# Branch-A LayerNorm as a background task of the gated branch projections, and buffer reuse tracked by address range

### Which function is being tuned?

```python
xn = rmsnorm(x, norm_mix[l])
a_in, a_gate, g_u, g_v, c_b, c_c, c_h, p_in, gate_logits = jnp.split(xn @ w_in[l], split_points, axis=-1)
a, st = causal_dwconv(a_in * jax.nn.sigmoid(a_gate), past_conf[l], conf_dw[l])      # 31 taps, 512 channels
br_a = jax.nn.silu(layernorm(a, conf_ln_g[l], conf_ln_b[l])) @ w_branch[l, 0]
u = jax.nn.gelu(g_u)
v = layernorm(jax.nn.gelu(g_v), gmlp_ln_g[l], gmlp_ln_b[l])
br_b = chunk_spatial_gate(u, v, gmlp_ws[l], gmlp_b[l]) @ w_branch[l, 1]
z, st = causal_dwconv(c_c * c_h, past_sconv[l], sconv_dw[l])                        # 3 taps
br_c = (c_b * z) @ w_branch[l, 2]
pm, st = multiscale_pool(p_in, past_pool[l], start_pos)
...
br_d = pm @ w_branch[l, 3]
g = jax.nn.sigmoid(gate_logits).reshape(B, T, N_BRANCH, D_MODEL)
merged = g[:, :, 0] * br_a + g[:, :, 1] * br_b + g[:, :, 2] * br_c + g[:, :, 3] * br_d
x = x + merged @ w_o[l]
...
```

### What does the change do?

Three things change. Every buffer of the shared area is entered with its address range, and `phase_switch` makes a new buffer wait only for the users of those buffers whose range it overlaps. The C/D chunks 2 and 3 now pump 5 taps at each of four places instead of 16 and 0, and the LayerNorm of branch A, which stood between these chunks behind a `drain()`, becomes a generator behind the convolution in the background list with its scratch in the convolution's input buffers. The gated products take the branches in the order B, C, D, A, pump 4 steps after each chunk of 128 channels, and drain what is left before the first unit that reads branch A.

```diff
@@ -175,35 +175,61 @@
+    REG = {}
+
+    def areg(key, off, n):
+        REG[key] = (off, off + n)
+        return off
+
...
-    S2 = fv(am.f(4 * 640), 4 * 640).rearrange("p (c t) -> p c t", c=4)
-    GLUB = [fv(am.f(1086), 1086) for _ in range(2)]
-    PBUF = fv(am.f(831), 831)
+    _o = am.f(4 * 640)
+    S2 = fv(_o, 4 * 640).rearrange("p (c t) -> p c t", c=4)
+    for i_ in range(4):
+        areg("S2_%d" % i_, _o + 640 * i_, 640)
+    GLUB = [fv(areg("GLUB%d" % i_, am.f(1086), 1086), 1086) for i_ in range(2)]
+    PBUF = fv(areg("PBUF", am.f(831), 831), 831)
...
     m1_end = am.p
+    LNA_SQ = [bv(REG["GLUB0"][0], 640), bv(REG["GLUB0"][0] + 320, 640)]
+    LNA_T = fv(REG["GLUB1"][0], 640)
...
     MIXK = ["MIX%d" % i for i in range(16)]
-
-    def phase_switch(new_keys, old_keys):
+    ALL_ARENA_KEYS = ARENA_KEYS_M1 + ARENA_KEYS_M2 + ARENA_KEYS_FFN + MIXK
+
+    def phase_switch(new_keys, old_keys=None):
         flush()
-        best = {}
-        for k in list(old_keys) + list(new_keys):
-            for o in tr.wr.get(k, []) + list(tr.acc.get(k, {}).values()):
-                sid = o.dma if o.dma else o.eng
-                if sid not in best or o.pos > best[sid].pos:
-                    best[sid] = o
-        for k in new_keys:
-            tr.wr[k] = list(best.values())
-            tr.acc[k] = dict(best)
+        upd = {}
+        for nk in new_keys:
+            lo, hi = REG[nk]
+            best = {}
+            for k in ALL_ARENA_KEYS:
+                klo, khi = REG[k]
+                if klo < hi and lo < khi:
+                    for o in tr.wr.get(k, []) + list(tr.acc.get(k, {}).values()):
+                        sid = o.dma if o.dma else o.eng
+                        if sid not in best or o.pos > best[sid].pos:
+                            best[sid] = o
+            upd[nk] = best
+        for nk, best in upd.items():
+            tr.wr[nk] = list(best.values())
+            tr.acc[nk] = dict(best)
 
     def ACT(out, in_, func, r, w, **kw):
         tr.op("act", lambda e: e.activation(out=out, in_=in_, func=func, **kw), r, w)
@@ -741,18 +774,46 @@
             branch_cd(1, False, 11)
             drain()
             branch_a_pair(1)
-            branch_cd(2, True, 16)
-            drain()
-            layernorm4(T, O_CLG + 4 * l, O_CLB + 4 * l, AF.Silu, lambda c: MIX[:, c, 0:T], lambda c: "MIX%d" % c)
-            branch_cd(3, False, 0)
+            branch_cd(2, True, 5)
+            branch_cd(3, False, 5)
+
+            def ln_a_gen(l=l):
+                gcol, bcol = O_CLG + 4 * l, O_CLB + 4 * l
+                g1, g2 = next_ps(), next_ps()
+                for c in range(4):
+                    for (a_, b_) in tiles(T):
+                        MM(PSG[g1][:, a_:b_], ONESB, S2[:, c, a_:b_], c == 0, c == 3, ["S2_%d" % c], ["PS%d" % g1])
+                for c in range(4):
+                    sq, sk_ = LNA_SQ[c % 2], "GLUB0"
+                    ACT(sq[:, 0:T], S2[:, c, 0:T], AF.Square, ["S2_%d" % c], [sk_])
+                    for (a_, b_) in tiles(T):
+                        MM(PSG[g2][:, a_:b_], ONESB_H, sq[:, a_:b_], c == 0, c == 3, [sk_], ["PS%d" % g2])
+                ACT(MEAN[:, 0:T], PSG[g1][:, 0:T], AF.Copy, [], ["PS%d" % g1, "MEAN"])
+                TT(LNA_T[:, 0:T], MEAN[:, 0:T], MEAN[:, 0:T], ALU.mult, ["MEAN"], ["GLUB1"])
+                TT(LNA_T[:, 0:T], PSG[g2][:, 0:T], LNA_T[:, 0:T], ALU.subtract, [], ["PS%d" % g2, "GLUB1"])
+                yield
+                ACT(RSTD[:, 0:T], LNA_T[:, 0:T], AF.Sqrt, ["GLUB1"], ["RSTD"], bias=EPSB[:, 0:1], scale=1.0)
+                RECIP(RSTD[:, 0:T], RSTD[:, 0:T], [], ["RSTD"])
+                yield
+                for c in range(4):
+                    TT(S2[:, c, 0:T], S2[:, c, 0:T], MEAN[:, 0:T], ALU.subtract, ["MEAN"], ["S2_%d" % c])
+                    TT(S2[:, c, 0:T], S2[:, c, 0:T], RSTD[:, 0:T], ALU.mult, ["RSTD"], ["S2_%d" % c])
+                    ACT(MIX[:, c, 0:T], S2[:, c, 0:T], AF.Silu, ["S2_%d" % c], ["MIX%d" % c],
+                        scale=PRM[:, gcol + c:gcol + c + 1], bias=PRM[:, bcol + c:bcol + c + 1])
+                    yield
+            bg.append(ln_a_gen())
 
             phase_switch(ARENA_KEYS_M2, ARENA_KEYS_M1)
             units = []
             for mb in range(4):
-                for b in range(4):
+                for b in (1, 2, 3, 0):
                     units.append((mb, b))
             pend = None
-            for (mb, b) in units:
+            for ui, (mb, b) in enumerate(units):
+                oi = ui % 4
+                if ui == 3:
+                    drain()
+                    phase_switch(["MG%d" % m_ for m_ in range(16)])
                 wv, wk = wload([(w_in[l][:, GATES + b * 2048 + mb * 512:GATES + b * 2048 + (mb + 1) * 512], 16, 512)])
                 bi = cnt["brw"] % 3
                 cnt["brw"] += 1
@@ -773,17 +834,18 @@
                         for (a, b_) in tiles(T):
                             MM(PSG[gbr][:, a:b_], bw[:, kc, mi * 128:(mi + 1) * 128], MIX[:, b * 4 + kc, a:b_],
                                kc == 0, kc == 3, [bk, "MIX%d" % (b * 4 + kc)], ["PS%d" % gbr])
-                    if b == 0:
+                    if oi == 0:
                         TT(ACC[mi][:, 0:T], PSG[gbr][:, 0:T], SIG[si][:, 0:T], ALU.mult, ["SIG%d" % si],
                            ["PS%d" % gbr, "ACC%d" % mi])
                     else:
                         TT(PROD[:, 0:T], PSG[gbr][:, 0:T], SIG[si][:, 0:T], ALU.mult, ["SIG%d" % si],
                            ["PS%d" % gbr, "PROD"])
-                        if b < 3:
+                        if oi < 3:
                             TT(ACC[mi][:, 0:T], ACC[mi][:, 0:T], PROD[:, 0:T], ALU.add, ["PROD"], ["ACC%d" % mi])
                         else:
                             TT(MG[:, m, 0:T], ACC[mi][:, 0:T], PROD[:, 0:T], ALU.add, ["PROD", "ACC%d" % mi],
                                ["MG%d" % m])
+                    pump(4)
             def hsf_group(pc, l=l):
                 rows_in_multi([sf_in[l][0:2 * NS, (4 * pc + q) * 128:(4 * pc + q + 1) * 128] for q in range(4)],
                               2 * NS, [(HSF[:, 4 * pc + q, :, :], "HSF") for q in range(4)], 2)
```

More of the change, by code:

```diff
@@ L176, in build_nc @@
     ARENA = pm.p
+    REG = {}
+    def areg(key, off, n):
+        REG[key] = (off, off + n)
+        return off
     am = Mem(ARENA)
-    MIX = bv(am.f(8 * 640), 16 * 640).rearrange("p (c t) -> p c t", c=16)
+    _o = am.f(8 * 640)
+    MIX = bv(_o, 16 * 640).rearrange("p (c t) -> p c t", c=16)
+    for i_ in range(16):
+        areg("MIX%d" % i_, _o + 320 * i_, 320)
     after_mix = am.p
-    S2 = fv(am.f(4 * 640), 4 * 640).rearrange("p (c t) -> p c t", c=4)
-    GLUB = [fv(am.f(1086), 1086) for _ in range(2)]
@@ L183, in build_nc @@
-    PBUF = fv(am.f(831), 831)
-    SCBUF = PBUF[:, 0:642]
[L185 to L188, removed]
+    _o = am.f(4 * 640)
[4 more added lines that the diff above has]
+    PBUF = fv(areg("PBUF", am.f(831), 831), 831)
@@ L189, in build_nc @@
+    SCBUF = PBUF[:, 0:642]
+    PMB = [bv(areg("PMB%d" % i_, am.f(320), 320), 640) for i_ in range(2)]
+    TMPS = [fv(areg("TMP%d" % i_, am.f(832), 832), 832) for i_ in range(6)]
+    _vtb = am.f(640)
+    areg("VTB0", _vtb, 320)
+    areg("VTB1", _vtb + 320, 320)
+    VTB = [bv(_vtb, 640), bv(_vtb + 320, 640)]
+    STGM = fv(areg("STGM", am.f(510), 510), 510)
     m1_end = am.p
+    LNA_SQ = [bv(REG["GLUB0"][0], 640), bv(REG["GLUB0"][0] + 320, 640)]
+    LNA_T = fv(REG["GLUB1"][0], 640)
     am = Mem(after_mix)
-    MG = bv(am.f(8 * 640), 16 * 640).rearrange("p (c t) -> p c t", c=16)
@@ L192, in build_nc @@
[L192 to L195, removed]
+    _o = am.f(8 * 640)
+    MG = bv(_o, 16 * 640).rearrange("p (c t) -> p c t", c=16)
+    for i_ in range(16):
+        areg("MG%d" % i_, _o + 320 * i_, 320)
+    SIG = [fv(areg("SIG%d" % i_, am.f(640), 640), 640) for i_ in range(2)]
+    PROD = fv(areg("PROD", am.f(640), 640), 640)
@@ L196, in build_nc @@
+    ACC = [fv(areg("ACC%d" % i_, am.f(640), 640), 640) for i_ in range(4)]
+    BRW = [bv(areg("BRW%d" % i_, am.f(1024), 1024), 2048).rearrange("p (k n) -> p k n", k=4) for i_ in range(3)]
     m2_end = am.p
     am = Mem(ARENA)
[L198 to L206, removed]
+    HSF = fv(areg("HSF", am.f(88 * 32), 88 * 32), 88 * 32).rearrange("p (c s k) -> p c s k", c=88, s=16)
+    _o = am.f(4 * 640)
+    SGB = fv(_o, 4 * 640).rearrange("p (c t) -> p c t", c=4)
@@ new lines, in build_nc @@
+    for i_ in range(4):
+        areg("SGB%d" % i_, _o + 640 * i_, 640)
+    ACTB = bv(areg("ACTB", am.f(2 * 640), 2 * 640), 4 * 640).rearrange("p (c t) -> p c t", c=4)
+    HB = [fv(areg("HB%d" % i_, am.f(642), 642), 642) for i_ in range(2)]
+    CVB = [fv(areg("CVB%d" % i_, am.f(640), 640), 640) for i_ in range(2)]
+    FT = [fv(areg("FT%d" % i_, am.f(640), 640), 640) for i_ in range(2)]
+    STG = [fv(areg("STG%d" % i_, am.f(4 * 34), 4 * 34), 4 * 34).rearrange("p (c k) -> p c k", c=4) for i_ in range(2)]
@@ L207, in build_nc @@
```

(5 more changed lines are left out.)

### Where does the old version spend its time?

One profiled execution on the slowest core, in us unless ns is written; L12 is line 12 of the kernel. 1 busy time (PEld: TensorE's weight loads), 2 busy tenths in 40 slices (PEclk: granted clock), 3 DMA queues, 4 the chain that ended last, 5 costly groups with the idle time before them and its releaser, 6 DMA issues.

```text
span 5721.8 us, 90109 instructions; the slowest of 8 cores (5688.5 to 5721.8 us)
## 1 busy us (share of the span) xinstructions
PE 4739.6 (83%) x34088; PEld 2541.4 (44%) x34776; DVE 3001.8 (52%) x4673; ACT 1142.0 (20%) x2784; POOL 422.9 (7%) x408
## 2 busy tenths in 40 slices
PE   4659989999748998999764399899986449999997
PEld 2335545555424554555432145454443225544444
DVE  2662236666473224666526622377763652247776
ACT  2111112121201112121220111133232111123223
POOL 1100000000100000000100010000011000000000
PEclk8879989999879998999877699999997779989998
DMA  7839866676937874776844199767795429866774
GB/s 106 71 48 137 121 93 98 109 126 109 90 45 100 125 116 77 130 123 112 143 59 45 20 150 134 112 118 123 120 130 63 56 40 150 126 109 116 122 130 95
DMA packets 710211, 585.89 MB, mean 102 GB/s; under 512 B 275136, under 2 KB 676760, under 8 KB 709784
## 3 DMA queue, kind: packets, MB, share of 16 engines
q0 software_dynamic: 667968, 545.29, 66.2%
q1 hardware_dynamic: 41816, 34.80, 2.3%
HBM read 1108.73 MB, written 16.56 MB: 197 GB/s over the span
## 4 chain that ended last, share of the span: by engine, by line
PE 67%; DVE 15%; DMA 9%; issue 5%; ACT 3%; SPq 1%; DVEq 0%; POOL 0%; ACTq 0%; POOLq 0%
PE PS L257 66%; DVE AR L241 10%; DMA AR<-f_dn 5%; DVE AR L232 3%; ACT AR L229 3%; DVE AR L254 1%; PE PS L260 1%; DMA AR<-f_up 1%; DMA AR<-w_in 1%; DVE AR L236 1%; SPq L263 1%; DMA AR<-xw 1%; ACT L229 1%; DVEq L86 0%; DVE AR L248 0%
## 5 line engine op out<-in xcount | busy, mean ns | idle before, releaser
L257 PE MATMUL PS<-AR 128*128 128x512 bf16 (+2 forms) x33208 | 4598.1, 298 | 674.8 <-DVE AR L241 265.2
L257 PEld LDWEIGHTS PS<-AR 128*128 128x128 bf16 x33896 | 2426.4, 100 | 2829.1 <-issue 941.3
L232 DVE TENSOR_TENSOR AR<-PS,AR 128x640 f32<-128x640 f32 (+4 forms) x1144 | 850.0, 753 | 1356.6 <-PE PS L257 1316.4
L241 DVE SCALAR_TENSOR_TENSOR AR<-AR 128x640 f32<-128x640 f32 (+6 forms) x2056 | 1315.4, 646 | 202.0 <-DVE AR L241 5.1
L229 ACT ACTIVATE AR<-PS 128x640 f32<-128x640 f32 (+11 forms) x1167 | 598.8, 516 | 3561.6 <-PE PS L257 3029.0
L229 ACT ACTIVATE AR<-AR 128x2 f32<-128x2 f32 (+8 forms) x1554 | 515.0, 348 | 758.1 <-PE PS L257 356.3
L232 DVE TENSOR_TENSOR AR<-AR 128x576 bf16<-128x576 f32 (+13 forms) x552 | 416.3, 757 | 386.6 <-ACT AR L229 275.2
L236 DVE TENSOR_SCALAR AR<-AR 128x512 f32<-128x512 f32 (+1 forms) x576 | 275.6, 478 | 430.7 <-ACT AR L229 404.4
L260 PE MATMUL PS<-AR 128*128 128x128 f32 (+6 forms) x880 | 166.0, 330 | 302.8 <-ACT AR L229 101.8
L263 POOL DMA_DIRECT2D AR<-w_in x192 | 220.4, 1159 | 2064.1 <-PE PS L257 1879.3
L260 PEld LDWEIGHTS PS<-AR 128*128 128x128 f32 (+6 forms) x880 | 115.8, 164 | 346.4 <-issue 338.5
(11 more groups left out here) (4 smaller groups left out, 0.4 us busy)
## 6 DMA issues: line engine op xcount, KB each, us to landing
AR<-f_up POOLq DMA_DIRECT2D x88, 2048.0 KB, 17.0
AR<-w_in POOLq DMA_DIRECT2D x64, 2048.0 KB, 20.1
AR<-f_dn POOLq DMA_DIRECT2D x44, 2048.0 KB, 24.6
AR<-w_in POOLq DMA_DIRECT2D x128, 512.0 KB, 13.7
AR<-w_br POOLq DMA_DIRECT2D x64, 512.0 KB, 21.4
AR<-w_o POOLq DMA_DIRECT2D x16, 2048.0 KB, 15.9
AR<-xw SPq DMA_DIRECT2D x36, 256.0 KB, 12.4
y<-AR SPq DMA_DIRECT2D x36, 256.0 KB, 2.6
```

Source lines behind the costliest of these rows:

```text
L232: tr.op(eng, lambda e: e.tensor_tensor(out=out, in0=in0, in1=in1, op=op), r, w)
L241: tr.op(eng, lambda e: e.scalar_tensor_tensor(out=out, in0=in0, scalar=scalar, in1=in1, op0=op0, op1=op1), r, w)
L257: tr.op("pe", lambda e: e.matmul(out, lhsT, rhs, start=start, stop=stop), r, w)
```

### What were the times without the change?

| | |
|---|---|
| time, median of 2 runs | 5829.23 us (5738.82 to 5919.64) |
| the profiled execution, its own time | 5723.35 us |
| its span on the slowest core | 5721.8 us |
| PE (TensorE) busy | 4739.6 us, 83% |
| DVE (VectorE) busy | 3001.8 us, 52% |
| ACT (ScalarE) busy | 1142.0 us, 20% |
| chain that ended last | PE 67%, DVE 15%, DMA 9%, issue 5%, ACT 3% |
| mean granted TensorE clock | 0.906 to 0.916 of full on the 8 cores |

### Faster or slower?

The edit saved 2.6% of the run time.

| | before | after |
|---|---|---|
| time, median | 5740.63 us (10 runs) | 5587.73 us (11 runs) |
| ratio, with its 95% interval | | 0.9741 [0.9718, 0.9763] |
| spans of the 8 cores | 5688.5 to 5721.8 us | 5525.8 to 5608.6 us |
| PE waiting for the tap line (L241, now L274) | 265.2 us | 141.4 us |

The account below looks back on a forecast made before the run. It took TensorE's wait for VectorE's tap backlog at the mixer's end as the bound: 2 x 40 + 2 x 33 = 146 us off 5739 gives about 5595, plus a little for unseen stalls: 5605 us, range 5545 to 5705.

Parts of the forecast that it names:

- VectorE would be free about 41 us earlier, and the products start at 350 instead of 403 us: End of first-pass mixer: 42 taps leave third chunk, VectorE free near 316 not 357 us; products 53 us earlier.
- The LayerNorm comes back inside the products, 7 us of work and 6 us of waits: Gated products: LayerNorm adds 7 us of statistics on TensorE and about 6 us of waiting for squares.
- There is room beside the products for 22 us of taps and 11 us of normalising: Products: TensorE busy 409.7 of 413 us, VectorE only 104.7, so 22 us of taps and some 11 of normalising fit.
- Narrower waits let the branch weights start early: Before the products: branch weights wait only for buffers they overlap, starting near 339 us; issue and 8 us transfer follow.
- 40 us for each layer of the first pass, 33 for each of the second, 146 in all: Mixer stages: net saving per layer, 2 x 40 + 2 x 33 = 146 us over both passes.
- The way to the other side (stalls of DMA and in-order engines beside the products): Products: DMA already 0.90 busy, in-order engines could stall; 15 us net loss per layer pass, 5800 us; no separate chance.

### Why was the prediction right?

The main cause of the 153 us: TensorE no longer stands behind a backlog of convolution taps on VectorE. Before, all 62 taps of the second channel pair were queued by the end of the third C/D chunk, and the LayerNorm and the fourth chunk followed them in the order of the calls; after, 42 of them are queued later, 22 of these beside gate products that keep TensorE busy anyway. TensorE's wait for tap instructions fell from 265.2 to 141.4 us on the slowest core, and its busy time hardly changed (4739.6 and 4759.8 us). The four mixer stages (two passes of two layers, each from the LayerNorm of branch B to the feed-forward block, median of the 8 cores; "the mixers" below) shrank by 151.6 us in sum, the other stages by next to nothing.

- **VectorE would be free about 41 us earlier, and the products start at 350 instead of 403 us.** Right, and some us too hopeful. On the slowest core VectorE ended the third chunk's taps at 318.2 us (316 was expected) and the fourth chunk at 348.5 (344). The first branch weights were issued at 344.2 us (339; before: 395.1), and the branch products ran from 352.4 instead of 403.2 us, 51 us earlier where 53 were expected.

```profile
403.21 56.99 PE L257 MATMUL PS<-AR 128*128 128x512 bf16 x410 [2.62 <-DMA AR<-w_br]
```

```profile
352.35 41.30 PE L290 MATMUL PS<-AR 128*128 128x512 bf16 x221 [2.18 <-DMA AR<-w_br]
```

- **The LayerNorm comes back inside the products, 7 us of work and 6 us of waits.** Right: core 4 shows 6.3 us of statistics (4 x 1.16 in f32 and 4 x 0.43 for the squares) and 5.3 us of waits (0.49 + 3 x 0.98 + 1.88), 11.6 where 13 were expected. With the products 48.8 us earlier on that core this gives 37.2 us less for the first mixer; measured were 37.7.
- **There is room beside the products for 22 us of taps and 11 us of normalising.** Right, and shown to be most of the gain. With the 22 taps drained ahead of the products and all else as changed, the kernel took 0.985 of before and the mixers 76.8 us more (19.2 us for a layer pass; the 22 taps, 0.99 us apart in the first pass, are 21.8). With the LayerNorm ahead too it took 0.990 and the mixers another 34.4 us more. So 111 of the 152 us come from work beside the products. The other 40 us are the even spread over the chunks, the fourth chunk's release from behind the LayerNorm, and the narrower waits; no run parts them.
- **Narrower waits let the branch weights start early.** Right, as a small term that lives only with the new schedule. With the old waits in the changed kernel the first branch weights were issued 5.6 us later and the mixers took 29.5 us more (ratio 0.978 against 0.974, intervals that overlap); in the kernel before, the narrower waits alone gave 0.998 [0.995, 1.000], since there the wait ends with the last tap and the LayerNorm, whatever buffers it names (argued from the order of the calls).
- **40 us for each layer of the first pass, 33 for each of the second, 146 in all.** Measured 35.9, 37.3, 43.8 and 34.6 us, 151.6 in all. The first pass came out 3 to 4 us under its 40, and the second 11 and 2 us over its 33, so the closeness of the sum (146 and 151.6) is in part luck. The 33 us were a guess, and the only price of a tap in the prediction was the 0.99 us of the first pass. In the second a tap takes two instructions and 1.24 us, so the 42 taps that leave the third chunk are 52 us there and not 42; the products start 58.4 and 53.9 us earlier in the stage on core 6, and 14 and 17 us of that go back inside them. 5605 us was predicted and 5588 us measured.
- **The way to the other side (stalls of DMA and in-order engines beside the products).** It didn't come. DMA was busy 0.79 over the products on core 4 after (0.82 before), TensorE's waits for gate and branch weights on the slowest core were 12.3 us in the whole run (14.8 before), and the stalls are the 5.3 us above.

What the prediction did not see is how little the order of the branches does by itself. With taps and LayerNorm ahead of the products, taking branch A first instead of last cost 7.9 us over four mixers, where I expected 68. ScalarE's first sigmoid stood behind the four Silus of the LayerNorm, in the order of the calls, and TensorE waited 5.1 us for it even with branch A last. A late reader alone did not hide the chain here; it was hidden where its instructions were also queued between those of the products, as the background list does.

One estimate failed: for taps and LayerNorm both ahead of the products I expected a loss of 36 to 60 us and got 90 (111 in the mixers). I had taken the statistics off the products without putting them in front of them, where TensorE spends 7 us on them with their waits, and I had not seen the 5.1 us of waiting for the sigmoid.

Not tried: a pace other than 4 steps beside the products, and another split of the taps over the C/D chunks. At the pace of 4 the background list is empty after the seventh of the twelve chunks of 128 channels that come before branch A is read, and its last Silu ends at 402.1 us on core 4, 62 us behind the products' start, so there may be room for more of the taps.

### What carries over to other kernels?

When an engine's queue is in order, look for the wait that ends a long backlog, and ask how much of that backlog could be queued later beside a stage in which that engine is nearly idle; the gain is then the backlog's length moved, less what its dependants cost where they land. Queue the moved work in small steps between the host stage's own instructions: in one block ahead of it, even with its reader last, it gave back 90 of 153 us. Count an operation's cost in every pass: here the same tap took 0.99 us in one and 1.24 us in the other. Narrower buffer waits are worth something only when nothing else ends at the same time: alone nothing that the times can tell (0.998 [0.995, 1.000]), with the schedule 29.5 us of mixer time, about 0.5%.

### What did the runs show of the hardware?

In the profiled execution after, TensorE of cores 6 and 7 was granted neither its full nor its half clock but 0.81 for some 155 us around the start of the first products. Core 4, then core 6, the same stretch (the last three figures are granted clock, DMA share and GB/s):

```profile
352.00:460.00 108.00, 102.70 (x724) 57.26 (x722) 52.54 (x60) 25.51 (x32) 7.66 (x8) 0.98 0.94 135
```

```profile
352.00:460.00 108.00, 103.61 (x591) 55.12 (x604) 52.04 (x59) 22.70 (x28) 5.72 (x6) 0.79 0.88 120
```

Core 6 is as busy but gets through 591 matmuls (core 7 through 615) where core 4 gets through 724, and its first mixer took 655.6 us, against 629.6 to 634.0 on cores 0 to 5. That is some 23 us of the slowest core's span, so the span understates the gain: 113 us on the slowest core, 152 in the mixers' medians. The same level shows in one other profiled execution, that with only the taps ahead of the products: some 470 us on cores 4 and 5, from 118 us on, and some 400 us on cores 6 and 7, from 5223 us on. There the first mixer took 697 to 700 us on cores 4 and 5 and 650 to 651 on the other six. From 470 to 600 us cores 4 and 5 were granted 0.81 and got through 794 and 795 matmuls, while cores 6 and 7 of the same die, as busy, were granted 1.00 and got through 940 and 959. What sets it off, the runs don't show. The Trainium skill (TensorE: Matmul & The Clock Gate, Part 1) describes a limiter at 13/16 of the clock, once three cores of a die run dense matmuls. The level agrees with 0.81. The condition doesn't describe these traces: they show the level on two cores of a die while the other two run dense products at full clock, and in the kernel before all eight cores ran the first 400 us of products at 0.98 to 1.00.

A change of function table cost ScalarE 1.28 us in these rows, one load with no gap before the next activation (386.36 to 387.66 us in the run with taps and LayerNorm both ahead of the products). The Trainium skill (ScalarE: Activation LUTs, What ACT_TABLE_LOAD costs) gives 1283 ns for the load, which agrees, and adds 1380 ns for a drain, which does not show there.
